# The gate columns of the first projection computed inside the time mixing, from stored parts of x

## The edit

The six gate blocks of 256 columns leave `project_in`. There, SyncE stores the high and low parts of x to HBM as each of the first 11 row tiles is split. In `time_mix` the gates are made as 33 pieces (3 column blocks of 512, 11 row tiles) of 24 matmuls, two pieces a step, the first behind `blocks_of_two`, the second behind level 3. ScalarE loads the parts of x and the weights (a ring of three slices), makes the high part and copies the results out, VectorE makes the low part, SyncE stores. A bank of PSUM is freed for it: U moves beside rhs, the "r" transposes and half of group 1's products move to bank 1, and one mask moves ahead of the next step.

```diff
-CW_REC, CW_GATE, CW_ODD = REC_W // 8, GATE_W // 6, AW
+CW_REC, CW_GATE, CW_ODD = REC_W // 8, GATE_W // 3, AW
...
+                if parts_out is not None and n < X_TILES:
+                    sp.wait_ge(s["x_split"], n + 1)
+                    for j, part in enumerate((x_high, x_low)):
+                        sp.dma_start(parts_out[n, :, j, :, 0:rows], part[:, :, lo:lo + rows].bitcast(FP32)).then_inc(s["parts_stored"], 16)
...
-        PREP, S_BANK, U_BANK, R_BANK = 2, 3, 5, 6
+        PREP, S_BANK, G_BANK, R_BANK = 2, 3, 5, 6
+        U_AT = GW
...
-        turn_bank = {"b": PREP, "z": S_BANK, "k": S_BANK + 1, "r": U_BANK}
+        turn_bank = {"b": PREP, "z": S_BANK, "k": S_BANK + 1, "r": 1}
+        a_bank = lambda g, h: 1 + 3 * h if g else 2 + h
...
+        PIECES = [(c, t) for c in range(GATE_W // CW_GATE) for t in range(X_TILES)]
+        TURNS = KD * len(PIECES)
+        A_STEP = KD * SLOTS
...
             for t in range(STEPS):
-                run([(masks, t, 0), (level, t, 1), (masks, t, 1), (norm_a, t - 2), (prep_cprev, t + 1), (level, t, 2),
+                run([(masks, t, 0, 0, 1), (turned_w, t, *range(8)), (level, t, 1), (masks, t, 1, 1), (norm_a, t - 2), (prep_cprev, t + 1), (level, t, 2),
...
-                     (mask_zb, t + 1, 0), (blocks_of_two, t + 1, 0), (mask_zb, t + 1, 1), (blocks_of_two, t + 1, 1),
+                     (mask_zb, t + 1, 0), (blocks_of_two, t + 1, 0), (mask_zb, t + 1, 1), (masks, t + 1, 1, 0), (blocks_of_two, t + 1, 1),
...
+            def high_gw(c, k):
+
+                i = KD * c + k
+                act.wait_ge(s[f"gw{i % GW_RING}"], 16 * (i // GW_RING + 1))
+                a.copy(gw_high[:, k, :], gw[:, i % GW_RING, :]).then_inc(s["gw_high"], 1)
+                if GW_RING - 1 <= i + GW_RING - 1 < KD * (GATE_W // CW_GATE):
+                    if i:
+                        act.wait_ge(s["gw_low"], i)
+                        load_gw(i + GW_RING - 1)
...
+                elif name == "r" and t:
+                    pe.wait_ge(s["tx_new"], tx_count(t - 1, L, 1))
...
+                if g:
+
+                    pe.wait_ge(s["masked"], 4 * t + 1)
...
+            def gate_turns(t, *slots):
+
+                for i in slots:
+                    turn = A_STEP * t + i
+                    if not 0 <= turn < TURNS:
+                        continue
+                    n, k = divmod(turn, KD)
+                    c, tile = PIECES[n]
+                    slot, rows = n % SLOTS, x_rows(tile)
+                    if k == 0:
+                        pe.wait_ge(s[f"gx{slot}"], 16 * (n // SLOTS + 1))
+                        if n:
+                            pe.wait_ge(s["g_out"], n)
+                    if tile == 0:
+                        pe.wait_ge(s["gw_low"], KD * c + k + 1)
+                    for j, (x, w) in enumerate(((0, gw_high), (0, gw_low), (1, gw_high))):
+                        m = mm(bank[G_BANK][0:rows, :], gx[:, slot, x, k, 0:rows], w[:, k, :],
+                               start=(k == 0 and j == 0), stop=(k == KD - 1 and j == 2))
+                    m.then_inc(s["g_mm"], 1)
...
-                run([(rec, t - 1, 0, "values"), (blocks_of_two, t, 0), (blocks_of_two, t, 1), (rec, t - 1, 0, 0), (level_y, t, 1), (level_tx, t, 1),
+                run([(rec, t - 1, 0, "values"), (blocks_of_two, t, 0), (blocks_of_two, t, 1), (gate_turns, t, *range(8)), (rec, t - 1, 0, 0),
+                     (level_y, t, 1), (level_tx, t, 1),
...
+                     (gate_turns, t, *range(8, 16)),
                      (rec, t - 1, 1, 0), (level_y, t, 4), (prep_a, t + 2), (rec, t - 1, 1, 1), (level_tx, t, 4), (rec, t - 1, 1, 2),
...
-            project_in(nc, "ei", x_high, x_low, chunks(a["w_rec"], CW_REC, rec_tiles) + chunks(a["w_gate"], CW_GATE, gate_tiles), even_in,
-                       x_source=a["xT"], ident=ident, pad_rows=pad_rows)
+            project_in(nc, "ei", x_high, x_low, chunks(a["w_rec"], CW_REC, rec_tiles), even_in,
+                       x_source=a["xT"], ident=ident, pad_rows=pad_rows, parts_out=x_parts)
```

More of the change, by code:

```diff
@@ L94, in _, with project_in @@
                         sp.sem_clear(sem)
-def project_in(nc, ph, x_high, x_low, chunks, kept, x_source=None, ident=None, pad_rows=(), few=None):
+def project_in(nc, ph, x_high, x_low, chunks, kept, x_source=None, ident=None, pad_rows=(), few=None, parts_out=None):
     NB = 6
@@ L122, in project_in @@
         s = Sems(nc, ctx, ph, "one ident_zero ident w_high w0_high w0_low w_split tile_done even_out odd_out "
-                              "x_high x_split x_loaded0 x_loaded1 " + " ".join(f"stored{i}" for i in range(NB)), kept)
+                              "x_high x_split x_loaded0 x_loaded1 parts_stored " + " ".join(f"stored{i}" for i in range(NB)), kept)
         block = ctx.enter_context(nc.Block())
@@ L274, in _ @@
                     sp.dma_start(dst, stage[row:row + count, n % NB, 0:cw]).then_inc(s[f"stored{n % NB}"], 16)
+                if parts_out is not None and n < X_TILES:
+                    sp.wait_ge(s["x_split"], n + 1)
+                    for j, part in enumerate((x_high, x_low)):
+                        sp.dma_start(parts_out[n, :, j, :, 0:rows], part[:, :, lo:lo + rows].bitcast(FP32)).then_inc(s["parts_stored"], 16)
+            if parts_out is not None:
+                sp.wait_ge(s["parts_stored"], 32 * X_TILES)
             for i in range(NB):
@@ L361, in time_mix @@
 def time_mix(nc, ident, p_pad, p_s, p_sp, consts, state_in, rw, y_prompt, y_sample,
-             state_p_out, state_s_out, shift_p_out, shift_s_out, kept, beside):
+             state_p_out, state_s_out, shift_p_out, shift_s_out, kept, beside, x_parts, w_gate, gates_out):
     mu, w0, w2, a0, a2, k_k, k_a, r_k, gn_g, gn_b = rw
@@ L370, in sb @@
             return ctx.enter_context(nc.sbuf_tensor(f"em_{name}", shape, FP32))
-        V_RING, BD_RING, PEND_RING, BONUS_RING = 6, 3, 3, 5
+        V_RING, BD_RING, PEND_RING, BONUS_RING, GW_RING = 6, 3, 3, 5, 3
         cur, prv = sb("cur", [P, SLOTS, NCH, 3, GW]), sb("prv", [P, SLOTS, NCH, 3, GW])
@@ L400, in time_mix @@
         rhs, U = sb("rhs", [P, GW]), sb("U", [P, GW])
+        part = lambda name, shape: ctx.enter_context(nc.sbuf_tensor(f"em_{name}", shape, FP32R))
+        gx = part("gx", [P, SLOTS, 2, KD, P])
+        gw_high, gw_low = part("gw_high", [P, KD, CW_GATE]), part("gw_low", [P, KD, CW_GATE])
+        gw = sb("gw", [P, GW_RING, CW_GATE])
+        gstage = sb("gstage", [P, SLOTS, CW_GATE])
         S = sb("S", [P, 4, GW])
@@ L410, in time_mix @@
                  "zb_in masked eye_in x1 y_mm ym tx_mm tx_new zk_mm rhs_mm rhs u_mm u s_mm s_new out_mm y_out "
-                 "centred ysq var rstd ynorm gated stored0 stored1 pool dve", kept)
+                 "centred ysq var rstd ynorm gated stored0 stored1 pool dve "
+                 "gx0 gx1 gw0 gw1 gw2 gw_high gw_low g_mm g_out g_stored0 g_stored1", kept)
         block = ctx.enter_context(nc.Block())
@@ L444, in tx_count, with switch @@
             return 2 * (LEVELS * t + lv) + g + 1
-        turn_bank = {"b": PREP, "z": S_BANK, "k": S_BANK + 1, "r": U_BANK}
+        turn_bank = {"b": PREP, "z": S_BANK, "k": S_BANK + 1, "r": 1}
+        a_bank = lambda g, h: 1 + 3 * h if g else 2 + h
+        a_pair = lambda g: psum[:, 1:5:3, :] if g else psum[:, 2:4, :]
         STEPS = NT + 2
+        PIECES = [(c, t) for c in range(GATE_W // CW_GATE) for t in range(X_TILES)]
+        TURNS = KD * len(PIECES)
+        A_STEP = KD * SLOTS
+        def switch(turn):
+            n, k = divmod(turn, KD)
+            return (PIECES[n][0] + 1, k) if n + 1 < len(PIECES) and PIECES[n + 1][0] != PIECES[n][0] else None
         def run(parts):
@@ L490, in sides, with store_gates @@
                                dram[e_rows[e], :].rearrange("p (q h v) -> p q h v", q=2, h=2)[:, :, h, :])
+            def store_gates(n):
+                c, t = PIECES[n]
+                sp.wait_ge(s["g_out"], n + 1)
+                sp.dma_start(gates_out[t * P:t * P + x_rows(t), c * CW_GATE:(c + 1) * CW_GATE], gstage[0:x_rows(t), n % SLOTS, :])\
+                    .then_inc(s[f"g_stored{n % SLOTS}"], 16)
             load(0)
@@ L509, in _ @@
             for t in range(STEPS):
+                for n in range(SLOTS * t - SLOTS, SLOTS * t):
+                    if 0 <= n < len(PIECES):
+                        store_gates(n)
                 if t == 1:
@@ L521, in _ @@
                 sp.wait_ge(s[f"stored{b}"], 32 * len(range(b, NT, SLOTS)))
+                sp.wait_ge(s[f"g_stored{b}"], 16 * len(range(b, len(PIECES), SLOTS)))
             sp.wait_ge(s["state_out"], 16 * (2 + 2 * 4))
@@ L704, in mask_zb, with masks @@
                 dve.wait_ge(s["a_mm"], 2 * t + g + 1)
-                src = psum[:, 2 + 2 * g:4 + 2 * g, :].rearrange("p h (l k i) -> p l h k i", l=2, k=4)[:, :, :, ZB, :]
+                src = a_pair(g).rearrange("p h (l k i) -> p l h k i", l=2, k=4)[:, :, :, ZB, :]
```

(86 more changed lines are left out.)

## What the kernel has to compute

```python
def even_mix(x, shift_prev, s0, conv_prev, w_in, w_out, rw, conv_w):
    p = x @ w_in
    pA, zA, pB, zB = jnp.split(p, [A_SHIFT_W, A_SHIFT_W + A_WIDTH, A_SHIFT_W + A_WIDTH + 3 * B_WIDTH], axis=-1)
    yA, shift_new, s_new = rwkv7_mix(pA, shift_prev, s0, *rw)
    yB, conv_new = short_conv_mix(pB, conv_prev, conv_w)
    y = jnp.concatenate([yA.astype(x.dtype) * jax.nn.silu(zA), yB * jax.nn.silu(zB)], axis=-1) @ w_out
    return y, shift_new, s_new, conv_new
```

## Where the time went without the edit

| what | value |
|---|---|
| median of 3 runs | 2365.03 us (2364.68 to 2365.41) |
| span of the profiled execution (core 2, the slowest) | 2371.5 us |
| spans of the eight cores | 2342.8 to 2371.5 us |
| TensorE busy | 1884.4 us (79%) |
| VectorE busy | 825.7 us (35%) |
| ScalarE busy | 411.9 us (17%) |
| GpSimd busy | 886.1 us (37%) |

### One profiled run, no edit

The page is one execution under the profiler, slowest core; times in us unless marked ns, Lnnn a source line. Parts: engine busy times, 40 slices in busy tenths (PEclk is TensorE's granted clock), DMA queues, the critical chain, the costliest instruction groups (busy, mean ns, idle before and its releaser), DMA issues. The chain is left out here.

```text
span 2371.5 us, 49478 instructions; the slowest of 8 cores (2342.8 to 2371.5 us)
## 1 busy us (share of the span) xinstructions
PE 1884.4 (79%) x22061; PEld 1594.2 (67%) x22061; DVE 825.7 (35%) x1463; ACT 411.9 (17%) x873; POOL 886.1 (37%) x487
## 2 busy tenths in 40 slices
PE   4999999999993657878788888088968999963354
PEld 4999999999992546777777777034436777752221
DVE  3200000000001627878887876144441000041224
ACT  2100000000000212333333333011211000031210
POOL 3111111113314515656565653366632557400102
PEclk9999999999996768998989899598878999976777
DMA  7411122112214491121212110654513333248422
GB/s 195 131 65 51 66 68 68 64 63 82 81 44 105 104 162 40 41 65 41 65 40 65 40 41 12 179 189 151 158 30 123 112 111 108 76 121 178 148 87 73
DMA packets 112795, 215.98 MB, mean 91 GB/s; under 512 B 14508, under 2 KB 64356, under 8 KB 112408
## 3 DMA queue, kind: packets, MB, share of 16 engines
q1 hardware_dynamic: 102448, 171.26, 26.6%
q0 software_dynamic: 10112, 41.53, 5.3%
q10 hardware_dynamic: 24, 0.02, 0.0%
HBM read 161.94 MB, written 69.26 MB: 97 GB/s over the span
## 5 line engine op out<-in xcount | busy, mean ns | idle before, releaser
L196 PE MATMUL ei_ps<-ei_w_high,x_high 128*128 128x336 f32 (+4 forms) x1616 | 493.3, 305 | 30.0 <-DVEq L240 23.1
L196 PE MATMUL ei_ps<-ei_w_high,x_low 128*128 128x336 f32 (+4 forms) x1616 | 493.8, 306 | 0.0
L196 PE MATMUL ei_ps<-ei_w_low,x_high 128*128 128x336 f32 (+4 forms) x1616 | 493.4, 305 | 0.0
L196 PEld LDWEIGHTS ei_ps<-ei_w_high,x_high 128*128 128x128 f32 (+2 forms) x1616 | 296.4, 183 | 32.4 <-DVEq L240 23.1
L196 PEld LDWEIGHTS ei_ps<-ei_w_low,x_high 128*128 128x128 f32 (+2 forms) x1616 | 296.7, 184 | 1.8
L196 PEld LDWEIGHTS ei_ps<-ei_w_high,x_low 128*128 128x128 f32 (+2 forms) x1616 | 295.8, 183 | 1.8
L225 DVE COPY ei_stage<-ei_ps 128x336 f32<-128x336 f32 (+4 forms) x101 | 48.3, 479 | 587.3 <-PE ei_ps L196 587.3
L161 POOL TENSOR_TENSOR ei_w_high<-ei_w,ei_one 128x2688 fp32r<-128x2688 f32 (+1 forms) x13 | 54.2, 4166 | 505.9 <-PE ei_ps L196 497.4
L1164 PE MATMUL eo_b<-eo_w,eo_yT 128*128 128x512 f32 (+1 forms) x352 | 178.1, 671 | 8.7 <-ACT eo_yT L1279 8.7
L196 PE MATMUL oi_ps<-oi_w_high,x_high 128*128 128x512 f32 (+1 forms) x352 | 142.7, 405 | 6.1 <-POOL oi_w_low L164 6.1
L225 ACT COPY ei_stage<-ei_ps 128x336 f32<-128x336 f32 (+4 forms) x101 | 42.1, 416 | 599.3 <-PE ei_ps L196 599.3
(11 more groups left out here) (269 smaller groups left out, 3254.0 us busy)
## 6 DMA issues: line engine op xcount, KB each, us to landing
oi_w<-in_odd_w_in POOLq DMA_DIRECT2D x10, 2048.0 KB, 9.9
s_p<-ei_stage SPq DMA_DIRECT2D x120, 168.0 KB
eo_taps<-s_p SPq DMA_DIRECT2D x30, 512.0 KB, 8.9
em_cur<-s_p SPq DMA_DIRECT2D x32, 384.0 KB, 5.4
em_prv<-s_p SPq DMA_DIRECT2D x32, 384.0 KB, 7.2
ei_w<-in_w_rec POOLq DMA_DIRECT2D x8, 1344.0 KB, 8.5
s_p<-oi_stage SPq DMA_DIRECT2D x42, 256.0 KB, 2.0
out_kv_sample<-in_cache SPq DMA_DIRECT2D x1, 8160.0 KB
```

The lines of the kernel that those rows point to most:

```text
L196: mm = nc.tensor.matmul(ps[n % NB][0:rows, 0:cw], x[:, k, lo:lo + rows], y[:, b, k, 0:cw], start=(k == 0 and i == 0), stop=(k == KD - 1 an ...
```

## Expected

The prediction took TensorE to bound the projection that loses its gate columns. Its terms summed as 2365 - 187 + 195 - 50 + 16 + 24 + 25 = 2388 us, stated as 2385 us, range 2335 to 2430 us.

## Timing with the edit

Change in run time: +4.6%.

The kernel with the change takes 2476.5 us, median of 6 runs, against 2365.2 us for the kernel before on the same chip. Some executions of every kernel, two of these six among them (2524 and 2526 us), ran in a slower state in which the cores of one die show a lower clock; the ratios and times from here on leave them out. The ratio is then 1.0456, 95% interval 1.0438 to 1.0474, slower, or 108 us. The forecast was 2385 us, with a range of 2335 to 2430 us.

The account below looks back on a forecast made before the run.

Parts of the forecast that it names:

- Removing the gate blocks from the projection gives 187 us: Projection, TensorE-bound: removing 66 blocks of 24 matmuls takes away 1584 x 118 ns, 187 us, all on the path.
- The matmuls cost 195 us in the mixing: Mixing: 792 matmuls of 512 columns, 0.23 us each at full clock, 182 us, about 195 us at 0.91 granted.
- VectorE catches up behind the gate blocks: Mixing: VectorE, busy 158 us of 200, catches up behind the gate blocks, winning 3 us a step, 50 us.
- The moves in PSUM cost 16 us: Mixing: "r" transposes waiting for ScalarE's last group 1 copy, plus one more mask, cost 1 us a step, 16 us.
- The stores of x's parts cost 25 us: Projection's first block: 11 MB of new stores, some 48 us of transfers, put 25 us on TensorE.
- Weight changes 8 us each, 8 us at the start: Mixing: TensorE waits 8 us at each of two weight-block changes and 8 us once at the start, 24 us.
- The strongest way to the other side: Mixing: gate matmuls fill nearly all idle time, clock near 1.00, a step grows 7 us, not 10; ending near 2335 us.

## Looking back

### Why the prediction was wrong

The direction was right, the size was not: 20 us slower were forecast and 108 us were measured. The main cause of the loss is that the gate matmuls, moved into a stage in which TensorE idled some 7 to 8 us a step, covered none of that idle time. The first block of each step stood behind the wait in which much of it lies, and ran at the low clock besides. With that block moved ahead of the wait, and a third slot for its results, the kernel took 2389.7 us, 0.80% above the kernel before in place of 4.56%: some 89 of the 108 us are the place of that one block. In the kernel with the change ScalarE never waited for a slot, so the slot by itself, though not tried alone, is no likely source of the gain.

- **Removing the gate blocks from the projection gives 187 us: right.** Without any gates the kernel took 180 us less (172 to 188).
- **The matmuls cost 195 us in the mixing: too little, they took 218 us.** 0.23 us each at full clock was right: a block of 24 takes 5.7 us there, 0.24 us a matmul. But 182 us at a clock of 0.91 are 200 us, not 195, and the forecast applied the mixing's mean clock to both blocks. The low clock is not spread: in the two steps read closely the granted clock was 0.50 for 6 to 10 us, across the end of the wait and the first part of the block behind it. The first block took 7.4 to 8.0 us in most steps. The TensorE page of the Trainium skill, "TensorE: Matmul & The Clock Gate", section "What's actually happening", has the idle array at 1.2 GHz and the busy one at 2.4 GHz; the trace agrees, with 0.43 us and 0.22 us a matmul inside one block.
- **VectorE catches up behind the gate blocks, which gives 3 us a step, 50 us: this is the step that failed.** The forecast itself saw that the wait for VectorE's em_TX lies ahead of both blocks, and then still credited nearly half of the idle time. TensorE's idle time between the first and the last em_TX mask grew from 131 to 171 us, 18 us of it outside the weight changes, and the wait for em_TX from 3.0 to 5.3 us a step. In that stretch the mixing grew by 242 us: 212 us of gate blocks, 22 us of two weight changes, 8 us for all the rest. That VectorE has slack on average, busy 158 us of 200 before and 110 us after, says nothing of this wait. Its chain of masks starts only when TensorE ends the products (L1022) of the next tile, whatever VectorE won in mid-step:

```profile
952.82 0.42 DVE L741 TENSOR_TENSOR em_AM<-em_b,em_cst 128x256 f32<-128x256 f32 x1 [0.59 <-PE em_b L1022]
...
957.27 2.44 DVE L759 TENSOR_TENSOR em_TX<-em_AM,em_cst 128x256 f32<-128x256 f32 x1
```

- **Why the wait grew** is argued and not shown. One part is seen without any gates in the mixing: with the PSUM moves and the mask set ahead alone the wait grew from 3.0 to 4.4 us a step, at no cost in time, as other waits fell. The other may be GpSimd, whose shift of the next tile falls on VectorE's chain at the step's end. It did so in the kernel before too, where a mask of 0.42 us took 3.61 us beside a shift, but there the em_TX masks were mostly spared. The four masks of em_AM and em_TX in a step took 4.3 us on average before and 5.5 us after. The page "SBUF — State Buffer", section "Who interferes with whom", of the Trainium skill says that a VectorE instruction with two SBUF inputs contends with a GpSimd instruction that reads SBUF, and that the ports they share are locked exclusively; the trace agrees, with 0.42 us alone and 3.01 us beside a shift of 3.42 us. How much of the time this costs was not measured by itself. It may also be why leaving out two thirds of the gate matmuls, 127 us of TensorE's time, gave only some 82 us: TensorE's idle time rose by 37 us, and its clock fell from 0.89 to 0.85.
- **The moves in PSUM cost 16 us: wrong, nothing that can be told from zero.** Alone they gave a ratio of 1.0011 (0.9992 to 1.0030).
- **The stores of x's parts cost 25 us: right.** Alone they cost 0.94%, 22 us. In the profile of the kernel with the change the projection gave back 159 us of 187, which leaves 28 us; by the middle value of its eight cores it gave back 164 us.
- **Weight changes 8 us each, 8 us at the start: too little.** The two changes held TensorE 7.1 and 14.5 us. The start of the mixing took 25 us more: in the trace 14.5 us are TensorE's wait while ScalarE and VectorE split eight slices of weights, loaded through three slots, and 10 us the later arrival of the first tile, while x's parts and weights are loaded beside it. Neither was tried by itself.

The sum by what was measured: 2365 - 187 + 28 + 25 + 212 + 22 + 8 - 3 = 2470 us, where the -3 us behind the last mask hold the 33rd gate block. Against the terms of the forecast the largest miss, 42 us, is the idle time: -50 + 16 us were put down for VectorE's gain and the moves, and +8 us measured. The blocks and the start of the mixing add 17 us each.

The strongest way to the other side in the forecast, gate matmuls that fill nearly all of the idle time, hold the clock near 1.00 and lengthen a step by only 7 us, was a real one, but of another kernel: with the first block ahead of the wait most plain steps grew by 5 to 10 us and the granted clock was 0.95. Even that kernel was 0.8% slower than before, as the stores in the first column block, the start and the two weight changes still stood against it.

### What to carry to other kernels

Work that is moved to fill an engine's idle time can cover a wait only if it stands, in that engine's order, ahead of the instruction that waits. A share of idle time is not a budget: name the wait, and put the block before it. For TensorE the place counted twice here: behind the wait the block took 7.4 to 8.0 us, and ahead of it 5.7 us. And when a block is moved earlier, look at who frees its buffers: here a store at the head of SyncE's step turned into the new wait, and hid a gain of some 77 us (ratio 1.0406 against 1.0080) until a third slot was added.

### What the runs showed of the hardware

- In the kernel with the change, storing 11 MB from SBUF beside the loads of x brought the DMA engines, 0.69 to 0.93 busy between 20 and 40 us before, to 1.10 by the profile, at 282 to 286 GB/s. With the stores alone the median time to land a 512 KB load of x rose from 5.5 to 7.8 us, and the kernel took 22 us more.
- The clock is lost where TensorE idles and is paid by what comes next: the same 24 matmuls took 5.7 us and 7.9 us in one step.
- VectorE's small instructions were up to ninefold longer beside GpSimd's shift: 0.42 to 3.64 us for one that scales 512 elements a row (em_wa), and 0.42 to 3.61 us for a mask in the kernel before. In the mixing of six of these kernels, the one before included, the slowest VectorE row stood beside one of GpSimd's 1536-element rows.
